# Down projection of a gated ConvFFN: seven block products for eight in five of six pieces, with block sums on GpSimd

## The chip, the core and the metric

The kernel runs on one core of a Trainium2 chip. The metric is device microseconds from the start to the end of one execution, median of 3 runs. The core has five engines with queues of their own: TensorE (PE, with a queue of weight loads beside it), VectorE (DVE), ScalarE (ACT), GpSimd (POOL) and SyncE (SP), which here issues the DMAs. They meet only at semaphores, which the kernel sets and waits for by hand.

## What is computed

One layer over 1024 latent tokens with a prefix of 256 context tokens: modulated RMSNorm, an input projection, a recurrent branch and a windowed attention branch, a merge, and then the gated ConvFFN with which this text is concerned:

```python
def conv_ffn(h, w_up, conv_w, conv_b, w_down):
    u = dwconv(h @ w_up, conv_w, conv_b, FFN_CONV_W // 2)
    a, v = jnp.split(u, 2, axis=-1)
    return (jax.nn.gelu(a) * v) @ w_down
...
x = x + g2 * conv_ffn(hx2, w_up[l], ffn_conv_w[l], ffn_conv_b[l], w_down[l])
return rms_norm(x, final_norm_w)
```

Here D_MODEL = 1024, SEQ = 1024 and D_FF = 3072. All values are float32.

## The kernel before

Everything is held transposed: channels on the 128 partitions, tokens along the free axis. A "row" is a tile of 128 channels by 1024 tokens, so the hidden layer has 24 gated rows (FC) and the output 8 rows (KC). Each float32 operand of a product is split in two: a high part in the fp32r format (`_hi`, a Copy on ACT) and the remainder (`_lo`, one subtraction on DVE or GpSimd that reads the operand and its high part from SBUF). A product is then three matmuls of 128x128 by 128x512 (`three`, lines 900 to 902): high by high, low by high, high by low.

The up projection makes the hidden rows in pairs (gate row and value row). Two of the 24 pairs are plain products, the other 22 (`fast_pair`, NWP = 22) use seven block products of four chunks each where plain ones would use eight (the tokens are cut into two halves of 512, the inner dimension into two, the gate and value rows are the third pair of blocks). One such pair is 84 matmuls. Beside them DVE makes the weight sums, the low parts and the sums of the products, runs the convolution taps and multiplies gate by value into the tile `ca` (L2576). SP then stores `ca` to the scratch tensor `ffn_row_scratch` in HBM (L635), because SBUF has no room for 24 rows. ACT writes the next row's centre tap into the same `ca`, and waits for that store.

The down projection reads those rows back in four pieces (PIECES) of six rows (PK). For each piece the eight output rows are made in turn: six chunks by two token halves by three matmuls. Its weights come through `wst`, one 384 KB block for each output row and piece (`dn_high`, `dn_low`), and the finished PSUM tile is scaled by the gate and added to the residual row `x1t` in one DVE instruction (`add_down`, L2638). PE waits in `down_begin` for the low weights and for the PSUM tile to be read, and in the outer loop for the low parts of the rows (`g_low`). GpSimd does nothing after the second norm.

After the last piece come the squares of the eight output rows (ACT `osq`, DVE `osum`, L2704, one pair per row in turn through one buffer), the reciprocal root, the transposes on PE (`out_turned`, L1364) and the stores.

The order on every engine is the order of the code; there is no scheduler. Loops of the up projection are hardware loops, the down projection is unrolled.

Of the kernel before, what the change touches and what calls it, by code (L numbers as in the profile page):

```python
# [5 lines left out]
P = 128  # L27
# [16 lines left out]
PK = 6  # L44
PIECES = FC // PK
ND = PIECES * KC
# [48 lines left out]
def build(nc, D, out):  # L95
# [166 lines left out]
    piece_at = [[B + 32768, HX + 16384, HX + 32768], [HX, B + 49152, HX + 49152]]  # L262
    g_at = [[piece_at[e][k // 2] + 8192 * (k % 2) for k in range(PK)] for e in range(2)]
    g_hi = [[sb(f"g_hi{e}{k}", g_at[e][k], [P, SEQ], f32r) for k in range(PK)] for e in range(2)]
    g_lo = [[sb(f"g_lo{e}{k}", g_at[e][k] + 4096, [P, SEQ], f32r) for k in range(PK)] for e in range(2)]
    g_in = [[sb(f"g_in{e}{k}", g_at[e][k] + 4096, [P, SEQ]) for k in range(PK)] for e in range(2)]
    dn_at = [(TB, TB + 3072), (TB + 6144, TB + 9216), (RING + 16384, RING + 19456), (TB + 12288, TB + 16384)]
    dn_hi = [sb(f"dn_hi{q}", dn_at[q][0], [P, PK, P], f32r) for q in range(4)]
    dn_lo = [sb(f"dn_lo{q}", dn_at[q][1], [P, PK, P], f32r) for q in range(4)]
    x1t = [sb(f"x1t{m}", (B + 65536 if m < 4 else B + 16384) + 4096 * (m % 4), [P, SEQ]) for m in range(KC)]  # L270
    otile = [sb(f"otile{t}", (B + 32768 if t < 4 else HX + 16384) + 4096 * (t % 4), [P, D_MODEL]) for t in range(XT)]
# [12 lines left out]
    g_d = nc.dram_tensor("ffn_row_scratch", [FC, P, SEQ], f32).ap()  # L284

    ctx = ExitStack()
    with ctx:
# [26 lines left out]
            "st_diag": ("vc_s", 2), "st_spread": ("mask_b", 2), "st_sum": ("k_lo_s", 1),  # L314
# [14 lines left out]
        up_loaded, g_stored, dn_loaded, g_loaded_k = x_loaded[0:2], x_loaded[2:4], x_loaded[4:6], wm_loaded[0:PK]  # L329
# [11 lines left out]
        def o_bank(t):  # L341

            return (acc[0][:, :], acc[1][:, :], gp[:, 0:SEQ], gp[:, SEQ:2 * SEQ])[t % 4]

# [115 lines left out]
        def _(sp):  # L460
# [182 lines left out]
            def load_dn(n):  # L643
                if n >= 2:
                    sp.wait_ge(S["dn_ready"], AT["dn_ready"] + n - 1)
                q, m = divmod(n, KC)
                sp.dma_start(wst[n % 2][:, 0:PK, :], w_dn[q, m]).then_inc(dn_loaded[n % 2], 16)

            def load_row(j):
                q, k = divmod(j, PK)  # L650
                sp.dma_start(g_in[q % 2][k][:, :], g_d[j]).then_inc(g_loaded_k[k], 16)

            def up_step(e, i):
# [5 lines left out]
                elif w == NWP - 1:  # L659
                    sp.wait_ge(S["fac_ready"], AT["fac_ready"] + 7 * w - 1)  # L660
                    sp.wait_ge(S["wsum_done"], AT["wsum_done"] + 4 * w)
                    load_dn(0)
                    load_dn(1)
                else:
                    for q in range(2):
                        sp.wait_ge(g_stored[q], GS_AT + 16 * (FC // 2 - 1))
                    for k in range(PK):
                        if k % 2 == 0:
                            sp.wait_ge(S["up_full"], AT["up_full"] + 7 * (NWP - 1) + k // 2 + 1)
                        load_row(k)  # L670
                store_row(e, i)

            up_pairs(sp, up_step)
            load_dn(2)
            load_dn(3)
            sp.wait_ge(S["up_full"], AT["up_full"] + 7 * NWP)
            for m in range(4):
                sp.dma_start(x1t[m][:, :], x1_d[m]).then_inc(S["x1_loaded"], 16)
            store_row(FC - 1, 0)
            for m in range(4, KC):  # L680
                sp.dma_start(x1t[m][:, :], x1_d[m]).then_inc(S["x1_loaded"], 16)

            for q in range(PIECES):
                ahead, more = PK * (q + 1), q + 1 < PIECES
                load_dn(KC * q + 4)
                load_dn(KC * q + 5)
                if more:
                    if q == 1:
                        for e in range(2):
                            sp.wait_ge(g_stored[e], GS_AT + 16 * (FC // 2))  # L690
                    if q:
                        sp.wait_ge(S["dn_full"], AT["dn_full"] + KC * q)
                    for k in range(PK):
                        load_row(ahead + k)
                load_dn(KC * q + 6)
                load_dn(KC * q + 7)
                if more:
                    for n in range(KC * (q + 1), KC * (q + 1) + 4):
                        load_dn(n)
                else:  # L700
                    sp.dma_start(fncol[:, :], D["final_norm_w"].rearrange("(k p) -> p k", p=P),
                                 allow_slow_non_contiguous=True).then_inc(S["fn_loaded"], 16)
# [13 lines left out]
        def _(pool):  # L716
# [174 lines left out]
            low_w(W_S6 + 1)  # L891


        @block.tensor
        def _(pe):
# [443 lines left out]
            def down_part(n, k, h):  # L1339
                q = n // KC  # L1340
                return three(o_bank(n)[:, HALF * h:HALF * (h + 1)], dn_hi[n % 4][:, k, :], dn_lo[n % 4][:, k, :],
                             g_hi[q % 2][k][:, HALF * h:HALF * (h + 1)], g_lo[q % 2][k][:, HALF * h:HALF * (h + 1)],
                             k == 0, k == PK - 1)

            def down_begin(n):
                pe.wait_ge(S["dn_ready"], AT["dn_ready"] + n + 1)
                if n >= 4:
                    pe.wait_ge(S["dn_added"], AT["dn_added"] + n - 3)
# [17 lines left out]

            for q in range(PIECES):
                for k in range(PK):
                    pe.wait_ge(S["f_lo_s"], AT["f_lo_s"] + PK * q + k + 1)
                    for n in range(KC * q, KC * q + 4):  # L1370
                        if k == 0:
                            down_begin(n)
                            if n < 4:
                                busy = ("u2_done", "c22_done", "c21_done", "c12_done")[n]
                                pe.wait_ge(S[busy], AT[busy] + NWP)
                        for h in range(2):
                            last = down_part(n, k, h)
                        if k == PK - 1:
                            last.then_inc(S["dn_full"], 1)
                for n in range(KC * q + 4, KC * (q + 1)):  # L1380
                    down_begin(n)
                    for h in range(2):
                        for k in range(PK):
                            if n == ND - 1 and h == 1 and k == 4:
# [6 lines left out]
                        if n == ND - 1 and h == 0:  # L1391
                            last.then_inc(S["dn_half"], 1)
# [9 lines left out]
        def _(act):  # L1402
# [514 lines left out]
            def dn_high(n):  # L1917
# [5 lines left out]
                if n == 3:  # L1923
                    act.wait_ge(S["fac_ready"], AT["fac_ready"] + 7 * NWP)
# [876 lines left out]
```

## Time and profile before

| | us |
|---|---|
| median of 3 runs (range) | 1796.97 (1795.78 to 1797.33) |
| span of the profiled execution, first to last instruction | 1793.2 |
| what lies around the span, against the median | 3.8 |
| PE busy | 1759.5 (98%) |
| DVE, ACT, POOL busy | 1217.6, 716.4, 551.6 |
| first matmul of the down projection, from the span's start | 1515.6 |

The profile shows one execution. Its own time as a run is not among the three, so the 3.8 us around its span are the difference to the median. In a timeline each row gives start and duration in us, the engine, the code line, the operation, the tile written, the tiles read with their shapes, and in brackets how long the engine stood idle before it and for whom. Rows by line give the shortest, median and longest duration in ns. Busy time of PE is modelled: a matmul of 512 columns is shown with 389 ns, but the next starts while it drains.

### The profile page before, as it was taken

Reading aid. Unit: us, or ns where it says so; the run is one execution under the profiler, and the core shown is the slowest. Engines: PE = TensorE matmul, PEld = TensorE weight load, DVE = VectorE, ACT = ScalarE, POOL = GpSimd, SP = SyncE. Lnnn points to the kernel's source line nnn. Section 1 sums busy time; section 2 is a strip of 40 time slices with the busy share of each in tenths; the row PEclk is TensorE's granted clock in tenths of the full one; section 3 lists DMA queues with packets and bytes.
Section 4 is the critical chain, followed back from the end, with each engine's and each line's share of the span. In section 5 each row is a group of like instructions: output and inputs, shape, how many; then the busy total and the mean of one; then the engine's idle time right before and its main releaser. Section 6 shows DMA issues by size and latency. Waiting matters only on the chain.

```text
span 1793.2 us, 23179 instructions
## 1 busy us (share of the span) xinstructions
PE 1759.5 (98%) x8348; PEld 1467.8 (82%) x8348; DVE 1217.6 (68%) x1377; ACT 716.4 (40%) x918; POOL 551.6 (31%) x261
## 2 busy tenths in 40 slices
PE   7999999999999999999999999999999999999998
PEld 5897888888788789877888878888888888888887
DVE  7978666669516487878217379999989988514425
ACT  5335556566101188840002135444444444302205
POOL 1036666766345476635446710000000000000000
PEclk9999999999999999999999999999999999999999
DMA  9230111111344200057215512222122224523212
GB/s 372 68 112 27 58 60 50 50 50 46 136 149 159 70 1 0 1 178 255 83 58 201 167 43 94 94 82 94 73 82 91 82 84 163 191 97 127 68 36 94
DMA packets 55570, 176.90 MB, mean 99 GB/s; under 512 B 11730, under 2 KB 12114, under 8 KB 54868
## 3 DMA queue, kind: packets, MB, share of 16 engines
q1 hardware_dynamic: 46388, 147.22, 23.2%
q10 hardware_dynamic: 9120, 28.84, 5.0%
q8 instruction: 40, 0.66, 0.1%
q14 instruction: 22, 0.18, 0.0%
HBM read 139.86 MB, written 30.93 MB: 95 GB/s over the span
## 4 chain that ended last, share of the span: by engine, by line
PE 82%; DVE 10%; DMA 4%; issue 2%; ACT 2%; SPq 0%; POOL 0%; ACTq 0%; DVEq 0%; POOLq 0%
PE acc L900 16%; PE acc L901 16%; PE acc L902 16%; PE gp L900 10%; PE gp L901 10%; PE gp L902 10%; DVE wg L2391 2%; PE acc L1196 1%; DMA wg<-in_mod_rest 1%; DVE wgr L2391 1%; DMA wst<-in_w_in 1%; DMA wgr<-in_mod_rest 1%; DVE hx_lo L2254 1%; DVE y_lo L2254 1%; DVE T_lo L2524 0%
## 5 line engine op out<-in xcount | busy, mean ns | idle before, releaser
L900 PE MATMUL acc<-hx_hi,whi_both 128*128 128x512 f32 x672 | 263.0, 391 | 3.4 <-ACT sg L1404 1.5
L901 PE MATMUL acc<-hx_lo,whi_both 128*128 128x512 f32 x672 | 261.9, 390 | 0.0
L902 PE MATMUL acc<-hx_hi,wlo_both 128*128 128x512 f32 x672 | 261.7, 389 | 0.0
L726 POOL TENSOR_TENSOR whi_both<-wst,ones 128x1024 fp32r<-128x1024 f32 x57 | 149.8, 2628 | 258.7 <-PE acc L902 230.2
L728 POOL TENSOR_TENSOR wlo_both<-wst,whi_both 128x1024 fp32r<-128x1024 f32 x57 | 178.3, 3129 | 4.5
L900 PEld LDWEIGHTS acc<-hx_hi,whi_both 128*128 128x128 f32 x672 | 126.2, 188 | 32.9 <-ACT sg L1404 2.7
L902 PEld LDWEIGHTS acc<-hx_hi,wlo_both 128*128 128x128 f32 x672 | 126.2, 188 | 26.6
L901 PEld LDWEIGHTS acc<-hx_lo,whi_both 128*128 128x128 f32 x672 | 126.3, 188 | 25.1
L900 PE MATMUL acc<-T_hi,fac_hi 128*128 128x512 f32 x264 | 102.9, 390 | 0.3 <-DVE fac_lo L2563 0.3
L902 PE MATMUL acc<-T_hi,fac_lo 128*128 128x512 f32 x264 | 102.8, 389 | 0.0
L901 PE MATMUL acc<-T_lo,fac_hi 128*128 128x512 f32 x264 | 102.7, 389 | 0.0
L1404 ACT ACTIVATE dn_hi<-wst 128x768 fp32r<-128x768 f32 x32 | 27.0, 844 | 182.0 <-PE acc L902 120.8
L2638 DVE SCALAR_TENSOR_TENSOR x1t<-acc,rest,x1t 128x1024 f32<-128x1024 f32 x16 | 20.5, 1280 | 101.5 <-PE acc L902 101.5
L900 PE MATMUL gp<-g_hi,dn_hi 128*128 128x512 f32 x192 | 74.9, 390 | 1.0 <-DVE dn_lo L2631 1.0
L901 PE MATMUL gp<-g_lo,dn_hi 128*128 128x512 f32 x192 | 74.8, 389 | 0.0
L902 PE MATMUL gp<-g_hi,dn_lo 128*128 128x512 f32 x192 | 74.8, 389 | 0.0
L900 PE MATMUL acc<-g_hi,dn_hi 128*128 128x512 f32 x192 | 74.7, 389 | 0.0
L902 PE MATMUL acc<-g_hi,dn_lo 128*128 128x512 f32 x192 | 74.7, 389 | 0.0
L901 PE MATMUL acc<-g_lo,dn_hi 128*128 128x512 f32 x192 | 74.7, 389 | 0.0
L1404 ACT ACTIVATE fac_hi<-wsum 128x512 fp32r<-128x512 f32 x88 | 51.8, 624 | 49.7 <-DVE wsum L2555 40.9
L902 PE MATMUL gp<-B_hi,fac_lo 128*128 128x512 f32 x176 | 68.5, 389 | 0.0
L900 PE MATMUL gp<-B_hi,fac_hi 128*128 128x512 f32 x176 | 68.5, 389 | 0.0
(385 smaller groups left out, 4647.3 us busy)
## 6 DMA issues: line engine op xcount, KB each, us to landing
wst<-in_w_in SPq DMA_DIRECT2D x43, 512.0 KB, 3.5
wst<-in_w_up SPq DMA_DIRECT2D x26, 512.0 KB, 4.1
wg<-in_mod_rest ACTq DMA_DIRECT2D x24, 512.0 KB, 5.0
ffn_row_scratch<-ca SPq DMA_DIRECT2D x24, 512.0 KB, 2.6
wst<-in_w_down SPq DMA_DIRECT2D x32, 384.0 KB, 3.1
g_in<-ffn_row_scratch SPq DMA_DIRECT2D x24, 512.0 KB, 7.4
wup<-in_w_up SPq DMA_DIRECT2D x22, 512.0 KB, 4.1
wmod<-in_mod_first SPq DMA_DIRECT2D x16, 512.0 KB, 15.3
```

Source lines behind the costliest of these rows:

```text
L726: nc.gpsimd.tensor_tensor(whi[s][:, 0:kc, :], wst[s][:, 0:kc, :], ones_of(kc), mult).then_inc(S["w_hi"], 1)
L728: nc.gpsimd.tensor_tensor(wlo[s][:, 0:kc, :], wst[s][:, 0:kc, :], whi[s][:, 0:kc, :], sub)\
L900: mm(out_ap, w_h, x_h, start=first, stop=False)
L901: mm(out_ap, w_h, x_l, start=False, stop=False)
L902: return mm(out_ap, w_l, x_h, start=False, stop=last)
L1196: last = nc.tensor.transpose(pt_bank(j)[:, P * h:P * (h + 1)], prob[kh][:, h, P * kb:P * (kb + 1)], ident[:, :])
L1404: return nc.scalar.activation(o, x, f, **kw)
L2254: v.tensor_tensor(dst[:, c, :], src[:, c, :], hi[:, c, :], sub).then_inc(S[lo_sem], 1)
L2391: v.scalar_tensor_tensor(out=src, in0=src, scalar=1.0, in1=row, op0=mult, op1=mult, accum_out=rest[:, j // KC, j % KC:j % KC + 1]).then_in ...
L2638: v.scalar_tensor_tensor(out=x1t[m][:, :], in0=o_bank(n), scalar=rest[:, 3, m:m + 1], in1=x1t[m][:, :], op0=mult, op1=add).then_inc(S["dn_ ...
```

## The change

The down projection is cut into six pieces of four gated rows (ROWS = 4). Five of them (FAST = 5) are computed as blocks of two by two by two: even and odd gated rows, the two token halves, and pairs of output rows (PAIRS = 4). For each piece and pair of output rows, which is called a step here (20 steps, r = 0 to 19, four to a piece, n = 0 to 3 within it), seven products `f` of two chunks each replace eight, 42 matmuls in all. Their operands are:

- seven tiles of gated rows (`op_in`), three read from `ffn_row_scratch`, four that are sums and differences of the halves of an even and an odd row. GpSimd makes these four during the up projection from `ca` (`even_row`, `odd_row`) and SP stores them to a new scratch tensor `ffn_sum_scratch`; ACT's next write of `ca` waits for GpSimd too (`turn_read`);
- seven weight tiles of 128x256 for each step (`dn_source`), three read as they are, four sums that GpSimd makes (`weight_rows`, tiles `dsum`, one set, so the next step's sums wait until the low parts of this step's weights are all made: `dn_ready`). High parts on ACT, low parts on DVE (`dn_low`, tiles `df_lo`, one set).

Low parts of the `op` tiles, one per product and piece, are 128x1024 subtractions: six of seven on GpSimd, two in each of the steps n = 1, 2, 3 of the piece before, the seventh on DVE in step n = 3 (`low_by_pool`). Of the first piece GpSimd makes three and DVE four. Of the last, plain piece GpSimd makes all four.

The products of a step are added up over the five pieces in SBUF (`total`, 28 tiles of 128x512), by one DVE instruction each that reads PSUM and SBUF (`add_product`; in the first piece a copy). When a pair's last product is in, GpSimd forms the four output blocks with seven additions (`join`), and DVE adds them to the residual with four instructions (`mix_rows`). The sixth piece is plain: eight output rows of four chunks each (`plain_half`), added as before by `add_down`.

```diff
+KAP = 2
+ROWS = 2 * KAP
+FAST = FC // ROWS - 1
+PAIRS = KC // 2
+NF = 7
+NPROD = FAST * PAIRS * NF
...
+        def low_by_pool(j, f):
+
+            return f < 3 if j == 0 else f < 6 if j < FAST else True
...
+        def dn_source(r, f):
+
+            gate, value = wdr[r % 2][:, 0, :, :, :], wdr[r % 2][:, 1, :, :, :]
+            return (gate[:, 0, :, :], dsum[1][:, :, :], dsum[2][:, :, :], dsum[0][:, :, :], gate[:, 1, :, :],
+                    value[:, 1, :, :], dsum[3][:, :, :])[f]
...
+                nc.gpsimd.tensor_tensor(turn[0][:, :], ca[:, HALF:SEQ], ca[:, 0:HALF], sub).then_inc(S["turn_made"], 1)
+                nc.gpsimd.tensor_scalar(turn[1][:, :], ca[:, HALF:SEQ], 1.0, None, mult).then_inc(S["turn_read"], 1)
...
+                nc.gpsimd.tensor_tensor(turn[2][:, :], ca[:, HALF:SEQ], turn[0][:, :], sub).then_inc(S["turn_made"], 1)
+                wait(pool, S["turn_read"], AT["turn_read"] + 2 * t + 1)
+                nc.gpsimd.tensor_tensor(turn[1][:, :], ca[:, HALF:SEQ], turn[1][:, :], sub).then_inc(S["turn_made"], 1)
+                wait(pool, S["turn_made"], AT["turn_made"] + 4 * t + 2)
+                wait(pool, S["turn_stored"], AT["turn_stored"] + 64 * t + 16)
+                nc.gpsimd.tensor_tensor(turn[0][:, :], ca[:, 0:HALF], turn[2][:, :], sub).then_inc(S["turn_made"], 1)
...
+            def weight_rows(r):
+
+                g0, g1 = (wdr[r % 2][:, 0, q, :, :] for q in range(2))
+                v0, v1 = (wdr[r % 2][:, 1, q, :, :] for q in range(2))
+                pool.wait_ge(dn_loaded[r % 2], DN_AT + 16 * (r // 2 + 1))
+                if r:
+                    pool.wait_ge(S["dn_ready"], AT["dn_ready"] + NF * r)
+                nc.gpsimd.tensor_tensor(dsum[0][:, :, :], v0, v1, add).then_inc(S["dsum_done"], 1)
+                nc.gpsimd.tensor_tensor(dsum[2][:, :, :], g0, v0, sub).then_inc(S["dsum_done"], 1)
...
+            for r in range(FAST * PAIRS):
+                j, n = divmod(r, PAIRS)
+                if r + 1 < FAST * PAIRS:
+                    weight_rows(r + 1)
+                if n:
+                    for f in (2 * n - 2, 2 * n - 1):
+                        if f in op_of(j + 1) and low_by_pool(j + 1, f):
+                            operand_low(j + 1, f)
+                if j == FAST - 1 and n:
+                    join(n - 1)
+            join(PAIRS - 1)
...
+            def down_product(s):
+                j, n, f = s // (NF * PAIRS), s // NF % PAIRS, s % NF
+                pe.wait_ge(S["dn_ready"], AT["dn_ready"] + s + 1)
...
+                    pe.wait_ge(S["dn_total"], AT["dn_total"] + s - 7)
...
+                for k in range(KAP):
+                    last = three(dn_bank(s), df_hi[f][:, k, :], df_lo[f][:, k, :], op_hi[j % 2][f][:, k, :],
+                                 op_lo[j % 2][f][:, k, :], k == 0, k == KAP - 1)
...
+            def dn_high(r, f):
+                if f in SUM_ORDER:
+                    act.wait_ge(S["dsum_done"], AT["dsum_done"] + 4 * r + SUM_ORDER[f])
...
+                if r:
+                    act.wait_ge(S["dn_full"], AT["dn_full"] + NF * (r - 1) + f + 1)
...
+            for r in range(FAST * PAIRS):
+                j, n = divmod(r, PAIRS)
+                for f in range(NF):
+                    add_product(NF * r + f)
+                    if r + 1 < FAST * PAIRS:
+                        dn_low(r + 1, f)
...
+                    elif n == PAIRS - 1 and f == 1 and 6 in op_of(j + 1):
+                        operand_low(j + 1, 6)
```

On GpSimd the queue of before ends with the second norm; these are rows near its end, and only one more square sum and one more low part follow them (names of waited semaphores in brackets, `whi_both` and `wlo_both` the parts of a weight, `ssum` a sum of squares):

```order
L726 TENSOR_TENSOR whi_both<-wst_71,ones 128x1024 [waits acc_full,w_loaded0]
L728 TENSOR_TENSOR wlo_both<-wst_71,whi_both 128x1024 [waits w_hi]
L880 TENSOR_TENSOR ssum<-ssum,sqb 128x1024 [waits ssx_done,sqx_done]
L726 TENSOR_TENSOR whi_both<-wst_72,ones 128x1024 [waits acc_full,w_loaded1]
L728 TENSOR_TENSOR wlo_both<-wst_72,whi_both 128x1024 [waits w_hi]
```

Now, in a step n = 1, 2 or 3 of the down projection, it holds four weight sums and two low parts. `lru_e` is the semaphore that `dn_ready` reuses, `x_loaded5` the weights' DMA, `b_done` is `dsum_done`, `hx_m_c` is `f_hi_s`, set by ACT's high parts:

```order
L985 TENSOR_TENSOR dsum_302<-wdr_301 128x256 [waits lru_e,x_loaded5]
L986 TENSOR_TENSOR dsum_304<-wdr_301 128x256
L988 TENSOR_TENSOR dsum_303<-dsum_302,wdr_301 128x256 [waits b_done]
L990 TENSOR_TENSOR dsum_305<-wdr_301,dsum_303 128x256 [waits b_done]
L995 TENSOR_TENSOR op_lo_278<-op_in_292,op_hi_264 128x1024 [waits hx_m_c]
L995 TENSOR_TENSOR op_lo_279<-op_in_293,op_hi_265 128x1024 [waits hx_m_c]
```

So GpSimd goes from nothing to six two-operand instructions in each of these steps, the first of which waits for DVE's seventh low part of the step before.

On DVE the down projection of before alternates an addition of a whole output row from PSUM with a low part of 128x768 weights (`k_full` is `dn_full`, `c_sig` is `dn_hi_s`):

```order
L2638 SCALAR_TENSOR_TENSOR x1t_303<-acc,rest,x1t_303 128x1024 [waits k_full]
L2631 TENSOR_TENSOR dn_lo_295<-wst_71,dn_hi_291 128x768 [waits c_sig]
L2638 SCALAR_TENSOR_TENSOR x1t_304<-acc,rest,x1t_304 128x1024 [waits k_full]
L2631 TENSOR_TENSOR dn_lo_296<-wst_72,dn_hi_292 128x768 [waits c_sig]
L2638 SCALAR_TENSOR_TENSOR x1t_305<-gp,rest,x1t_305 128x1024 [waits k_full]
```

Now it alternates the addition of one product of 128x512 with one low part of 128x256 for the same product of the next step (`scan_done` is `dn_total`):

```order
L2810 TENSOR_TENSOR total_333<-gp,total_333 128x512 [waits scan_done,k_full]
L2792 TENSOR_TENSOR df_lo_313<-wdr_300,df_hi_306 128x256 [waits c_sig]
L2810 TENSOR_TENSOR total_334<-acc,total_334 128x512 [waits scan_done,k_full]
L2792 TENSOR_TENSOR df_lo_314<-dsum_303,df_hi_307 128x256 [waits c_sig]
L2810 TENSOR_TENSOR total_335<-acc,total_335 128x512 [waits scan_done,k_full]
```

The second low part reads `dsum_303`, GpSimd's third weight sum; every addition behind it waits in DVE's queue.

## Rows read from the trace of the kernel before

**Rows 1.** The page: span, PE's busy time, POOL by slices, one matmul group of six.
```profile
span 1793.2 us, 23179 instructions
...
PE 1759.5 (98%) x8348; PEld 1467.8 (82%) x8348; DVE 1217.6 (68%) x1377; ACT 716.4 (40%) x918; POOL 551.6 (31%) x261
...
POOL 1036666766345476635446710000000000000000
...
L900 PE MATMUL gp<-g_hi,dn_hi 128*128 128x512 f32 x192 | 74.9, 390 | 1.0 <-DVE dn_lo L2631 1.0
```

**Rows 2.** Busy time by stretch: up projection, then down projection; columns by engine, count in brackets.
```profile
1350.00:1400.00 50.00, 50.00 (x223) 41.41 (x222) 46.48 (x61) 21.07 (x29) 0.00 (x0) 1.00 0.20 73
1600.00:1650.00 50.00, 50.00 (x222) 41.43 (x221) 23.89 (x22) 12.36 (x14) 0.00 (x0) 1.00 0.19 56
```

**Rows 3.** Timeline of PE: two matmuls of the down projection, 55 apart.
```profile
1609.97 0.39 PE L900 MATMUL acc<-g_hi,dn_hi 128*128 128x512 f32 x1
...
1622.43 0.39 PE L901 MATMUL acc<-g_lo,dn_hi 128*128 128x512 f32 x1
```

**Rows 4.** Timeline, DVE beside POOL near the second norm.
```profile
1028.50 2.40 POOL L726 TENSOR_TENSOR whi_both<-wst,ones 128x1024 fp32r<-128x1024 f32 x1 [3.66 <-PE acc L902]
...
1029.66 1.28 DVE L2404 TENSOR_TENSOR rest<-rest,pcol 128x24 f32<-128x24 f32 x1
```

**Rows 5.** Timeline, POOL and DVE in the merge.
```profile
863.90 2.41 POOL L726 TENSOR_TENSOR whi_both<-wst,ones 128x1024 fp32r<-128x1024 f32 x1 [5.15 <-PE acc L902]
866.38 3.26 POOL L728 TENSOR_TENSOR wlo_both<-wst,whi_both 128x1024 fp32r<-128x1024 f32 x1
...
863.82 1.22 DVE L2382 TENSOR_TENSOR sg<-acc,sg 128x1024 f32<-128x1024 f32 x1 [7.32 <-PE acc L902]
865.08 2.31 DVE L2385 TENSOR_TENSOR yq<-sg,t 128x1024 f32<-128x1024 f32 x1
```

**Rows 6.** Lines of POOL: ns shortest/median/longest of one instruction.
```profile
L763 POOL TENSOR_TENSOR si<-si,xc x8: 733/743/1992, 151.1 to 438.7; 128x256 f32<-128x256 f32 x8
...
L820 POOL TENSOR_TENSOR q_lo<-yq,q_hi x16: 1263/1297/1310, 606.2 to 754.1; 128x512 fp32r<-128x512 f32 x16
...
L880 POOL TENSOR_TENSOR ssum<-ssum,sqb x6: 2385/2394/2402, 984.0 to 1033.4; 128x1024 f32<-128x1024 f32 x6
```

**Rows 7.** Lines of DVE and ACT, same columns.
```profile
L2130 DVE SCALAR_TENSOR_TENSOR xc<-acc,pcol,xc x24: 1272/1283/1284, 105.0 to 390.2; 128x1023 f32<-128x1023 f32 x16, 128x1022 f32<-128x1022 f32 x8
L2130 DVE SCALAR_TENSOR_TENSOR xc<-gp,pcol,xc x24: 473/482/486, 118.3 to 384.5; 128x255 f32<-128x255 f32 x16, 128x254 f32<-128x254 f32 x8
...
L1404 ACT ACTIVATE fac_hi<-wsum x88: 610/632/636, 1093.1 to 1496.8; 128x512 fp32r<-128x512 f32 x88
...
L1404 ACT ACTIVATE dn_hi<-wst x32: 827/847/849, 1504.2 to 1748.9; 128x768 fp32r<-128x768 f32 x32
```

**Rows 8.** Timeline of DVE, the end of one pair of the up projection.
```profile
1373.70 1.22 DVE L2576 TENSOR_TENSOR ca<-ca,cv 128x1024 f32<-128x1024 f32 x1
1374.83 1.22 DVE L2599 TENSOR_TENSOR uu<-acc,u 128x1024 f32<-128x1024 f32 x1
1376.08 0.69 DVE L2602 TENSOR_TENSOR uv<-acc,uu 128x512 f32<-128x512 f32 x1
1376.69 1.89 DVE L2563 TENSOR_TENSOR fac_lo<-wsum,fac_hi 128x512 fp32r<-128x512 f32 x3
...
1382.48 0.69 DVE L2592 TENSOR_TENSOR ug<-gp,uu 128x512 f32<-128x512 f32 x1 [1.36 <-PE gp L902]
```

**Rows 9.** DMAs of the gated rows into `g_in`, 512 KB each.
```profile
DMA to landing us min/median/max: 3.6/7.4/12.9
```

**Rows 10.** Timeline: PE's first matmul of the down projection; DVE in the tail.
```profile
1515.56 0.39 PE L900 MATMUL acc<-g_hi,dn_hi 128*128 128x512 f32 x1
...
1759.06 1.23 DVE L2704 TENSOR_TENSOR osum<-osum,osq 128x1024 f32<-128x1024 f32 x1 [1.18 <-ACT osq L1404]
...
1774.21 0.75 DVE L2713 SCALAR_TENSOR_TENSOR x1t<-gp,rest,x1t 128x512 f32<-128x512 f32 x1 [0.61 <-PE gp L902]
```

More of the change, by code:

```diff
@@ L267, in build @@
[L267 to L271, printed above, removed]
+    op_at = [[B + 32768, B + 40960, HX + 16384, HX + 24576, HX + 32768, HX + 40960, HX],
+             [HX + 8192, B + 49152, B + 57344, HX + 49152, HX + 57344, B + 65536, B + 73728]]
@@ new lines, in build @@
+    op_hi = [[sb(f"op_hi{e}{f}", op_at[e][f], [P, KAP, HALF], f32r) for f in range(NF)] for e in range(2)]
+    op_lo = [[sb(f"op_lo{e}{f}", op_at[e][f] + 4096, [P, KAP, HALF], f32r) for f in range(NF)] for e in range(2)]
+    op_in = [[sb(f"op_in{e}{f}", op_at[e][f] + 4096, [P, KAP, HALF]) for f in range(NF)] for e in range(2)]
+    turn = [sb(f"turn{q}", (B + 28672, B + 30720, TB + 32768)[q], [P, HALF]) for q in range(3)]
+    wdr = [sb(f"wdr{q}", RING + 4096 * q, [P, 2, 2, KAP, P]) for q in range(2)]
@@ L272, in build @@
+    otile = [sb(f"otile{t}", otile_at[t], [P, D_MODEL]) for t in range(XT)]
     fncol = sb("fncol", HX + 32768, [P, KC])
@@ new lines, in up_step @@
+            def up_step(e, i):
+                w = 2 * i + e
+                if isinstance(w, int) and w > FC - ROWS:
+                    return
+                if e == 1:
+                    odd_row(i)
+                else:
+                    even_row(i + 1)
+            even_row(0)
+            up_pairs(pool, up_step)
+            weight_rows(0)
+            for f in range(3):
+                operand_low(0, f)
+            for r in range(FAST * PAIRS):
[8 more added lines that the diff above has]
+                    join(n - 1)
@@ new lines, in mix_rows @@
+            def mix_rows(n):
+                dve.wait_ge(S["e_done"], AT["e_done"] + NF * n + NF)
+                for m, blocks in ((2 * n, (4, 6)), (2 * n + 1, (5, 3))):
+                    for h in range(2):
+                        part = slice(HALF * h, HALF * (h + 1))
+                        v.scalar_tensor_tensor(out=x1t[m][:, part], in0=total[n][blocks[h]][:, :], scalar=rest[:, 3, m:m + 1],
+                                               in1=x1t[m][:, part], op0=mult, op1=add).then_inc(S["x1_mixed"], 1)
@@ L2655, in up_step @@
                 product_of(w)
+                if not more:
+                    for f in range(4):
+                        dn_low(0, f)
                 bottom_right(e, i)
```

438 lines of the change are left out of this document (275 added, 163 removed).

## The prediction

> **What bounds the kernel now.** I read the page first: PE is busy for 1759.5 of 1793.2 us, and the slices of POOL show it idle in the last 16 of 40 [rows 1]. The busy times by stretch then tell the two stages apart: PE is busy without a gap in both, but beside it DVE has 46.5 of 50 us in the up projection and 23.9 of 50 in the down projection, GpSimd nothing in either [rows 2]. So the down projection is bound by PE alone, the up projection by PE with DVE 7% behind it. Matmuls start 12.46 / 55 = 0.2265 us apart [rows 3]; the six groups of 192 [rows 1] are 1152 matmuls, 261 us.
>
> Last I looked at what the trace shows where DVE and GpSimd work at once, because the change brings GpSimd into both stages. A DVE instruction of 24 columns, with both inputs in SBUF, begins at 1029.66 and takes 1.28 us; it ends at 1030.94, and the GpSimd instruction that was running ends at 1030.90 [rows 4]. Another of 1024 columns takes 2.31 us; the GpSimd instruction in its way ends 1.23 us after it began, and the remaining 1.08 us are its own work. GpSimd's next one, begun at 866.38, takes 3.26 us for 2.39: now it waits for DVE. But an instruction with one input in PSUM takes 1.22 us beside the same GpSimd instruction [rows 5]. So the two take turns, a whole instruction at a time, whenever DVE reads two tiles in SBUF; additions from PSUM go free.
>
> The Trainium skill has this as a rule (SBUF — State Buffer, section "Who interferes with whom"): a VectorE instruction with two SBUF inputs and a GpSimd instruction that reads SBUF exclude each other, and the later one waits for the earlier to finish. The same page (section "A bandwidth-pool intuition that's wrong") names the other idea, that both would go on at a reduced rate. By the rule the sum below is 1832 us, by the other idea the first rival's 1772. Rows 4 speak for the rule: 24 columns would not take 1.28 us at any shared rate.
>
> **The change part by part.** *Matmuls.* 20 steps of 42 and eight plain rows of 24 are 1032, 120 fewer: -27.2 us. A step is 42 x 0.2265 = 9.51 us of PE, and the 20 are 190 us.
>
> *Prices.* GpSimd: 0.74 us for 256 columns, 1.30 for 512, 2.39 for 1024 [rows 6]. DVE: three instructions of 512 columns start 0.60 us apart [rows 8], and 768 columns more cost 0.80 us [rows 7], so 0.33 us for a weight's low part of 256 and 1.13 for one of 1024. An addition of a product counts as 0.60, one of a whole row or a tap as 1.20 (1283 ns less the same overlap) [rows 7], a mixing instruction as 0.67, from 0.75 [rows 10]. ACT: 0.42 us for 256 columns, from 0.63 for 512 and 0.85 for 768 [rows 7]. A semaphore between engines counts as 0.1 us, from 866.38 against 863.90 + 2.41 [rows 5].
>
> *One step with n = 1 or 2.* GpSimd's sums for the next step wait for DVE's seventh low part of this step; call that moment 0. Sums 1 and 2 end at 0.84 and 1.91, with DVE's first low part between them; sum 3 ends at 2.65. ACT takes its high part until 3.17, but sum 4 has begun by then and ends at 3.49, so DVE's second low part runs until 3.82. Then GpSimd starts the first low part of 1024, until 6.21. DVE adds a product (free) and its third low part stands until 6.21, and runs to 6.54. The second of 1024 lasts to 8.93, DVE's fourth low part to 9.26. Three more additions with low parts, 0.93 each, end at 12.05. That is the earliest moment at which the next step's sums begin: 12.05 us against PE's 9.51. DVE alone would need 7 x 0.93 = 6.5 us.
>
> *The other steps.* With n = 0 there is nothing of 1024: 3.82 + 5 x 0.93 = 8.5 us; here ACT also waits for the next tiles, which need 7.4 us to land in the median [rows 9] and could make it 10. With n = 3 DVE has a low part of 1024 itself, in turn with GpSimd's: 13.8 us. A piece is 8.5 + 24.1 + 13.8 = 46.4 us against 38.1. In the first piece the last row's taps and product (four of 1.2 us, one of 1.13, between GpSimd's) make steps 0 and 1 10.9 and 16.8 us: 53.5. In the fifth the joins begin, seven additions of 1.30 us each: in step 17 three of them stand in DVE's way (14.2 us), the other four hold up the next sums, and step 18 takes 19.6; with step 16 that is 42.3. Nineteen steps: 53.5 + 3 x 46.4 + 42.3 = 235 us. The first moment 0 lies some 3.5 us after PE's first product (estimate, 2 to 5: a low part of 1024, perhaps behind one on GpSimd, and one of 256).
>
> *Plain piece and tail.* GpSimd has four joins of the second pair and two whole sets left, 18 additions, some 30 us with DVE's turns. DVE meanwhile has seven additions of products and three low parts (8.7 us), four mixing instructions behind a join each (7.9), two output rows with their low weights (4.8), four more mixing instructions (7.9), a row and a low part (1.8), eight mixing instructions without joins (5.4), and a row with its low part (1.8): 38.3 us, when PE could have been at its eighth row. The squares follow at 2.41 us a row, 1.23 and 1.18 of waiting [rows 10], 15.2 us for seven, and three more row additions, 3.6: the last row's first half begins 57 us after the last moment 0. From there the old kernel has 1793.2 - 1774.2 = 19.0 us to the end [rows 10]; six matmuls that stood in between (1.4) are gone: 17.6.
>
> *Block sums in the up projection.* After the product into `ca` DVE has 1.9 us of additions from PSUM, then three low parts [rows 8]. In an even row GpSimd's two instructions delay these by at most 1.0 us, in an odd row the second and third by 1.0 and 1.3. That is 3.3 us in two pairs, and DVE stands idle for 1.36 us in each [rows 8], 2.7 together. I take nothing; the bounds are 0 and, with all five in the way, 38 us. The next write of `ca` comes over 8 us later and is not reached. The added stores lie in DMA engines that are 20% busy [rows 2].
>
> *Sum.* Down projection's start at 1515.6 [rows 10] + 3.5 + 235 + 57 + 17.6 = 1828.7 us of span. With the 3.8 us that lie between the old span and the old median: **1832 us**, 35 more than before. If the fewer matmuls were all, it would be 1770.
>
> **The rivals.**
>
> 1. *PE stays the bound.* The two engines' turns in a piece add up to 16 x 0.74 + 6 x 2.39 + 28 x 0.33 + 1.13 = 36.6 us, less than PE's 38.1, and a low part is made most of a step before PE needs it. If both went on at a shared rate, or the order fell out well, only the matmuls would count: -27.2 and some 2 us of start, 1772. Against it: rows 4 and 5, and that sums, high part and low part follow one another in every step, so that nothing of GpSimd's can be moved ahead.
> 2. *The long subtractions cost half.* If each of 1024 stopped DVE for 0.9 us instead of 1.8, a step were 10.3, a piece 42 us, the nineteen steps 210, and the tail with fewer joins in the way 50: 1515.6 + 3.5 + 210 + 50 + 17.6 + 3.8 = 1800, about as before. No row shows such a half.
> 3. *The up projection is slowed too.* If all five GpSimd instructions stop DVE for their whole 1.3 us, two pairs of rows need 6.5 - 2.7 = 3.8 us more, ten times: 38 us on top, 1870. It decides from the point at which DVE's idle 1.36 us are used up. Against it: the first of each row meets DVE at additions from PSUM.
>
> **How the numbers follow.** Forecast 0.65, with its own range from 1812 (steps of 11.2 us) to 1852 (n = 0 at 10 us, and a longer tail). First rival 0.14, second 0.12, third 0.09. A difference under 0.2% (3.6 us) can't be told from none. Faster: the first rival and a quarter of the second, 0.17; same 0.05, out of the second; slower 0.78. The range from 1790 to 1860 leaves out most of the first rival and the third, about 2 in 10.
>
> **What the new profile would show.** For the forecast: PE at about three quarters busy in the down projection, waiting for `dn_lo`'s successor `df_lo` in gaps of 1 to 2 us; low parts of 256 on DVE with a shortest duration near 0.42 us and many over 1 us; four weight sums and two of 1024 on GpSimd every 12 us; PE's first plain matmul near 1757 instead of 1706; the tail waiting for DVE. In the up projection still 19.0 us for a pair (84 x 0.2265) and no waits of PE. Wrong if PE shows no gaps in the steps (first rival), if `df_lo` takes 0.42 us throughout, or if the first matmul of the down projection comes more than 10 us after 1515.6 (third).

## The result and the profile after

The changed kernel takes 1854.34 us (median of 4 runs, 1852.44 to 1857.69), the kernel before, run beside it, 1796.38 us (1795.39 to 1797.33): a ratio of 1.0323, with a 95% interval of 1.0308 to 1.0337. The forecast was 1832 us. The profiled execution has a span of 1852.5 us, against 1793.2.

From the page: busy time by engine, and POOL in 40 slices, against [rows 1].

```profile
PE 1765.9 (95%) x8228; PEld 1458.5 (79%) x8228; DVE 1380.9 (75%) x1609; ACT 747.8 (40%) x1049; POOL 816.0 (44%) x452
...
POOL 1046766674355566455456301212112124656690
```

The 120 matmuls are gone (8348 to 8228), and DVE and POOL are both busier. The down projection is no longer full; the waits and the busy times by stretch show it (us in total, times, longest; then busy us by engine as in [rows 2], the last three numbers being the granted share of TensorE's clock, the busy share of the DMA engines and GB/s).

```profile
POOL dsum L985 <- DVE df_lo L2792: 83.2, 17, 8.3
...
PE acc L1041 <- DVE df_lo L2792: 20.2, 10, 5.1
PE gp L1041 <- DVE df_lo L2792: 14.9, 8, 3.9
```
```profile
1600.00:1650.00 50.00, 45.34 (x191) 36.38 (x190) 41.95 (x62) 16.97 (x36) 28.25 (x22) 0.97 0.40 144
```

PE starts 191 matmuls in these 50 us where the old kernel started 222 [rows 2], and what it waits for is DVE's low parts of the weights. One step with n = 1 shows why. This is the timeline of DVE and POOL, from one moment 0 to the next:

```profile
1606.88 0.74 POOL L985 TENSOR_TENSOR dsum<-wdr 128x256 f32<-128x256 f32 x1 [7.31 <-DVE df_lo L2792]
...
1609.27 0.74 POOL L990 TENSOR_TENSOR dsum<-wdr,dsum 128x256 f32<-128x256 f32 x1
1609.68 0.62 DVE L2792 TENSOR_TENSOR df_lo<-dsum,df_hi 128x256 fp32r<-128x256 f32 x1 [1.18 <-ACT df_hi L1551]
1609.97 5.14 POOL L995 TENSOR_TENSOR op_lo<-op_in,op_hi 128x1024 fp32r<-128x1024 f32 x2
1610.21 0.68 DVE L2810 TENSOR_TENSOR total<-acc,total 128x512 f32<-128x512 f32 x1
1610.82 2.04 DVE L2792 TENSOR_TENSOR df_lo<-dsum,df_hi 128x256 fp32r<-128x256 f32 x1
1612.78 0.68 DVE L2810 TENSOR_TENSOR total<-acc,total 128x512 f32<-128x512 f32 x1
1613.38 2.02 DVE L2792 TENSOR_TENSOR df_lo<-dsum,df_hi 128x256 fp32r<-128x256 f32 x1
...
1615.91 0.41 DVE L2792 TENSOR_TENSOR df_lo<-wdr,df_hi 128x256 fp32r<-128x256 f32 x1
...
1618.33 0.74 POOL L985 TENSOR_TENSOR dsum<-wdr 128x256 f32<-128x256 f32 x1 [3.22 <-DVE df_lo L2792]
```

A low part of the same size takes 0.41 us when GpSimd is idle and 2.04 and 2.02 us when one of GpSimd's two long subtractions is running; the addition from PSUM between them takes its 0.68 us in either case. A step is 11.45 us, where PE needs 9.51.

In the up projection, the products into `ca` on DVE: first three rows of the kernel before, then three of after.

```profile
1242.17 1.22 DVE L2576 TENSOR_TENSOR ca<-ca,cv 128x1024 f32<-128x1024 f32 x1
1260.50 1.22 DVE L2576 TENSOR_TENSOR ca<-ca,cv 128x1024 f32<-128x1024 f32 x1
1278.83 1.22 DVE L2576 TENSOR_TENSOR ca<-ca,cv 128x1024 f32<-128x1024 f32 x1
```
```profile
1272.09 1.22 DVE L2737 TENSOR_TENSOR ca<-ca,cv 128x1024 f32<-128x1024 f32 x1
1292.49 1.22 DVE L2737 TENSOR_TENSOR ca<-ca,cv 128x1024 f32<-128x1024 f32 x1
1311.11 1.22 DVE L2737 TENSOR_TENSOR ca<-ca,cv 128x1024 f32<-128x1024 f32 x1
```

Before, they come 18.33 us apart until 1278.83 and 19.04 from 1297.54 on: DVE begins this stage behind PE, catches up by 0.71 us a pair, and from then on waits for PE. So 18.33 is DVE's need for a pair when it doesn't wait for PE; 0.85 us of it is a wait for ACT's last high part. After, they are 20.40 and 18.62 us apart in turn, up to the end of the stage: DVE never catches up.

### The profile page after: what moved, and what is told of

It reads as the page before. It is cut to its first block, busy times and chain, and to the rows that moved or that the text cites. A ratio compares the mean times of both kernels' runs of the same rounds, so it can differ in the third digit from the quotient of the medians.

```text
span 1852.5 us, 24240 instructions
## 1 busy us (share of the span) xinstructions
PE 1765.9 (95%) x8228; PEld 1458.5 (79%) x8228; DVE 1380.9 (75%) x1609; ACT 747.8 (40%) x1049; POOL 816.0 (44%) x452
## 4 chain that ended last, share of the span: by engine, by line
PE 51%; DVE 28%; issue 10%; DMA 3%; POOL 3%; ACT 3%; DVEq 1%; SPq 0%; ACTq 0%; POOLq 0%
PE acc L1041 11%; PE acc L1042 10%; PE acc L1043 10%; PE gp L1041 5%; PE gp L1043 5%; PE gp L1042 5%; DVE fac_lo L2724 4%; DVE df_lo L2792 2%; DVE ca L2699 2%; PE acc L1337 2%; DVE ca L2737 2%; DVE cv L2728 2%; DVE total L2810 1%; DVE uu L2760 1%; DVE x1t L2817 1%
## 5 line engine op out<-in xcount | busy, mean ns | idle before, releaser
L962 POOL TENSOR_TENSOR turn<-ca 128x512 f32<-128x512 f32 x11 | 14.3, 1299 | 217.2 <-DVE ca L2737 160.8
L2724 DVE TENSOR_TENSOR fac_lo<-wsum,fac_hi 128x512 fp32r<-128x512 f32 x88 | 80.1, 948 | 17.2 <-ACT fac_hi L1551 17.2
L2792 DVE TENSOR_TENSOR df_lo<-dsum,df_hi 128x256 fp32r<-128x256 f32 x80 | 72.6, 910 | 26.7 <-ACT df_hi L1551 26.7
L995 POOL TENSOR_TENSOR op_lo<-op_in,op_hi 128x1024 fp32r<-128x1024 f32 x31 | 82.9, 2695 | 20.6 <-ACT op_hi L1551 20.6
L969 POOL TENSOR_TENSOR turn<-ca,turn 128x512 f32<-128x512 f32 x10 | 13.0, 1301 | 152.9 <-DVE ca L2737 152.9
L1551 ACT ACTIVATE df_hi<-dsum 128x256 fp32r<-128x256 f32 x80 | 28.7, 406 | 126.6 <-POOL dsum L988 125.8
L1041 PE MATMUL gp<-op_hi,df_hi 128*128 128x512 f32 x144 | 61.3, 426 | 19.3 <-DVE df_lo L2792 14.9
L1551 ACT ACTIVATE cv<-uv,pcol 128x1024 f32<-128x1024 f32 x23 | 28.6, 1244 | 125.9 <-DVE uv L2776 125.9
L1041 PE MATMUL acc<-op_hi,df_hi 128*128 128x512 f32 x136 | 56.8, 418 | 20.2 <-DVE df_lo L2792 20.2
L1042 PE MATMUL gp<-B_lo,fac_hi 128*128 128x512 f32 x176 | 68.5, 389 | 0.0
```

The source lines that it names most:

```text
L995: nc.gpsimd.tensor_tensor(op_lo[j % 2][f][:, :, :], op_in[j % 2][f][:, :, :], op_hi[j % 2][f][:, :, :], sub)\
L1041: mm(out_ap, w_h, x_h, start=first, stop=False)
L1042: mm(out_ap, w_h, x_l, start=False, stop=False)
L1551: return nc.scalar.activation(o, x, f, **kw)
L2724: v.tensor_tensor(fac_lo[f][:, :, :], fac_source(e, f), fac_hi[f][:, :, :], sub).then_inc(S["fac_ready"], 1)
L2792: v.tensor_tensor(df_lo[f][:, :, :], dn_source(r, f), df_hi[f][:, :, :], sub).then_inc(S["dn_ready"], 1)
```

## The experiments

Theory: an instruction of GpSimd that reads SBUF and one of DVE with two inputs in SBUF take turns, in all the places where the kernel is late. The rivals were the order of the queues (sums, high part, low part, and GpSimd's long instructions in between), the added waits and stores, and transfers. In each diff `...` stands for unchanged code.

**Up projection: the sums made short.** All five are cut in this way.

```diff
-nc.gpsimd.tensor_tensor(turn[0][:, :], ca[:, HALF:SEQ], ca[:, 0:HALF], sub)
+nc.gpsimd.tensor_tensor(turn[0][:, 0:8], ca[:, HALF:HALF + 8], ca[:, 0:8], sub)
...
```


> The five GpSimd instructions per two hidden rows that make the block sums in the up projection are cut from 512 to 8 columns; their places, waits and stores stay (the sums are then not the right ones). Theory (taking turns): these instructions hold up DVE's low parts, so the pair period goes from 19.31/19.72 us in turn back to 19.04, the first pair of the up projection starts near 1096 instead of 1098.6, the first product of the down projection near 1520 instead of 1531.6 (the 3.8 us for GpSimd's three operand low parts at the start stay), and the median falls by 10 to 12 us to about 1843. Rival (the added stores, or ACT's wait for GpSimd before it may overwrite ca): all of that is still there, so the pair period stays near 19.5 and the median near 1854.

Measured: 1839.82 us (1839.32 to 1840.81), 14.5 less than after. The products into `ca` are 18.32 and then 19.04 us apart again, as before, and the first product of the down projection comes at 1519.55 instead of 1531.56. The cost is that of the five instructions themselves; the waits and stores, which stayed, cost nothing that can be seen: the 4.0 us by which this kernel's down projection still starts later than before are there at the first product into `ca` already. The 3.8 us at the start, which were expected to stay, went too: DVE came to its last addition `top_left` at 1516.87 instead of 1530.73, before PE asked for that bank.

**Order of SP's queue.**

```diff
             load_dn(2)
+            load_dn(3)
             store_row(FC - 1, 0)
             ...
-            load_dn(3)
```


> Only the order of two entries in SP's queue changes: the weights of step 3 are loaded before the store of the last gated row, not behind it. Theory: the second step of the down projection (22.0 us between the first weight sums of two steps) was long because GpSimd waited 13.0 us for these weights; it falls to the forecast's 16.8, and the median by 5 us to about 1849. Rival: the taps and the product of the last row in that step hold DVE as long anyway; the step falls by less than 2 us and the median stays within 2 us of 1854.

Measured: 1848.44 us (1847.47 to 1849.42), 5.9 less, and the second step falls from 21.97 to 16.00 us. In after the queue stood thus (timeline; SP's row is the store that waits for the last row's product):

```profile
1563.65 1.21 DVE L2737 TENSOR_TENSOR ca<-ca,cv 128x1024 f32<-128x1024 f32 x1
...
1564.89 0.36 SPq L658 DMA_DIRECT2D ffn_row_scratch<-ca  x1
...
1565.82 1.23 SPq L688 DMA_DIRECT2D wdr<-in_w_down  x2
1571.91 0.73 POOL L985 TENSOR_TENSOR dsum<-wdr 128x256 f32<-128x256 f32 x1 [12.99 <-DMA wdr<-in_w_down]
```

The load stood behind a store that stood behind a product at the end of DVE's queue for that step. These 6 us came back.

**GpSimd held as long, without reading,** from the second piece on. `blank` is the tile `op_lo[j % 2][f]`; the waits between the three memsets are left out here.

```diff
-nc.gpsimd.tensor_tensor(op_lo[j % 2][f][:, :, :], op_in[j % 2][f][:, :, :], op_hi[j % 2][f][:, :, :], sub)\
-    .then_inc(S["op_lo_pool"], 1)
+nc.gpsimd.memset(blank, 0.0).then_inc(S["blank_set"], 1)
...
+nc.gpsimd.memset(blank[:, 0, :], 0.0).then_inc(S["blank_set"], 1)
...
+nc.gpsimd.memset(blank, 0.0).then_inc(S["op_lo_pool"], 1)
```


> From the second piece on, each GpSimd low part of 1024 columns (2.57 us) is replaced by three memsets of about 2.6 us together: GpSimd is held as long and in the same place of its queue, but reads nothing in SBUF (the low parts are then zero). Theory (taking turns): DVE's low parts that follow the first two of a step take 0.33 to 0.45 us, steps n = 1 and 2 fall from 11.45 us to PE's 9.5 to 9.8, n = 3 from 13.1 to about 10.3, a piece from 46.5 to 40 or less, and the time by about 25 to 30 us. Rival (queue order: sums, high part and low part one after another, with the next sums behind the long instructions in GpSimd's queue): the steps stay at 11 us or more, since GpSimd's queue is as long as before.

Measured: 1816.05 us (one run), 38 less, more than the 25 to 30 expected; the memsets also replace the long subtractions for the last, plain piece. DVE and POOL in this kernel, then the busy times of the stretch:

```profile
1619.53 0.96 POOL L1000 MEMSET op_lo<- 128x1024 f32 x1
1619.97 0.41 DVE L2800 TENSOR_TENSOR df_lo<-dsum,df_hi 128x256 fp32r<-128x256 f32 x1
...
1620.54 0.53 POOL L1002 MEMSET op_lo<- 128x512 f32 x1
1620.90 0.41 DVE L2800 TENSOR_TENSOR df_lo<-wdr,df_hi 128x256 fp32r<-128x256 f32 x1
```
```profile
1600.00:1650.00 50.00, 50.00 (x222) 41.39 (x221) 40.89 (x81) 24.81 (x52) 38.95 (x50) 1.00 0.37 127
```

GpSimd is busy for 38.95 of 50 us, more than in after (28.25), and the low parts beside it take 0.41 us. PE is full, with 222 matmuls. The order of the queues is the same in both kernels; what GpSimd reads is not. This is what the Trainium skill says (SBUF — State Buffer, section "Who interferes with whom"): such a VectorE instruction collides with a GpSimd instruction that reads SBUF, not with one that only writes it. The runs agree, 0.41 us against 2.04.

**Two sets of sums.**

```diff
+                dsum = dsum2[r % 2]
...
-                    pool.wait_ge(S["dn_ready"], AT["dn_ready"] + NF * r)
+                    pool.wait_ge(S["dn_ready"], AT["dn_ready"] + NF * (r - 1))
```


> The weight sums get a second set of tiles, so that GpSimd can make the sums of a step while DVE still takes the low parts of the step before; nothing else changes. Theory (taking turns): the chain sums, high part, low part is gone but the turns stay: 4 x 0.74 + 2 x 2.57 + 7 x 0.33 = 10.4 us of turns in a step n = 1 or 2, so these go from 11.45 to 10.4 to 11.0, a piece from 46.5 to about 43, the median by 13 to 17 us to about 1839. Rival (it is the chain that makes the steps long): every step falls to PE's 9.5 us, a piece to 38 to 39, and the median by 35 us or more to below 1820.

The second set lies where one residual row was loaded, so that load moves behind the steps. Measured: 1827.24 us (1825.29 to 1828.42), 27 less: between the two. Of the four steps of a piece three fall to 8.7 to 10.6 us, the one with n = 0, in which ACT waits for tiles, rises to 12.6 to 13.5. DVE and POOL in a step of this kernel:

```profile
1618.47 0.41 DVE L2797 TENSOR_TENSOR df_lo<-wdr,df_hi 128x256 fp32r<-128x256 f32 x1
1618.50 0.98 POOL L993 TENSOR_TENSOR dsum<-dsum,wdr 128x256 f32<-128x256 f32 x1
1618.80 0.68 DVE L2815 TENSOR_TENSOR total<-gp,total 128x512 f32<-128x512 f32 x1
1619.40 0.41 DVE L2797 TENSOR_TENSOR df_lo<-dsum,df_hi 128x256 fp32r<-128x256 f32 x1
...
1620.38 5.17 POOL L1000 TENSOR_TENSOR op_lo<-op_in,op_hi 128x1024 fp32r<-128x1024 f32 x2
```

A sum now waits for the end of DVE's low part and then runs beside the addition from PSUM: 0.98 us for GpSimd, nothing for DVE. The turns are still there, but I had added up all of them, and four of the six GpSimd instructions of a step cost no turn once they needn't come before the first low part. So the single set of tiles was a cause of its own: the long steps needed both, the turns and the order that one set forces.

**Loads in portions.** The first part is SP's loop, the second ACT's.

```diff
-                if r % PAIRS == 0 and r // PAIRS < FAST:
...
-                    for f in op_of(j):
-                        load_operand(j, f)
...
+                    for f in ((0, 1, 2), (3, 4), (5, 6))[n]:
+                        if f in op_of(j):
+                            load_operand(j, f)
...
-                    if f == 3:
+                    if f == NF - 1:
                         for k in ((0, 1), (2, 3), (4, 5, 6), ())[n]:
```


> Two sets of weight sums and the earlier load of step 3's weights together, and the next piece's tiles loaded in three portions (three, two, two) over the steps n = 0 to 2 instead of seven at once, with ACT taking their high parts at the end of a step instead of in its middle. Theory: with two sets the steps n = 1 to 3 are at PE's pace already, and the steps n = 0 (12.6 to 13.5 us) are long because ACT stands 5.6 us before a tile that has not landed; they fall to 9.5 to 10.5, so that with the 6 us of the load order the median comes to about 1807 (1804 to 1812). Rival: these steps are long because GpSimd waits 5 us for the weights of the next step; that stays, and the median is 1820 or more.

Measured: 1813.78 us (1813.03 to 1816.08); it has the two sets and the new load order as well. The four steps of a piece take 8.4 to 10.7 us, a piece 37.7 to 39.5 us, where PE needs 38.1. In the steps that were long both waits are gone, ACT's for a tile and GpSimd's for weights, so the run alone does not part the theory from its rival. The trace with two sets does: there ACT's wait of 5.61 us for a tile ends at 1595.76, the load of the weights goes out only at 1603.60, behind the low parts that this wait holds up, and GpSimd has them at 1607.95. So the tiles came first. The time is 2 us above the range that was expected.

**The up projection's sums beside PSUM.**

```diff
-nc.gpsimd.tensor_scalar(turn[1][:, :], ca[:, HALF:SEQ], 1.0, None, mult).then_inc(S["turn_read"], 1)
+act_of(turn[1][:, :], ca[:, HALF:SEQ], ACT.Copy).then_inc(S["turn_read"], 1)
...
+wait(pool, S["fac_ready"], AT["fac_ready"] + 14 * t + 11)
 nc.gpsimd.tensor_tensor(turn[1][:, :], ca[:, HALF:SEQ], turn[1][:, :], sub).then_inc(S["turn_made"], 1)
...
+wait(pool, S["fac_ready"], AT["fac_ready"] + 14 * t + 13)
 nc.gpsimd.tensor_tensor(turn[0][:, :], ca[:, 0:HALF], turn[2][:, :], sub).then_inc(S["turn_made"], 1)
```


> As the kernel with the loads spread, and in the up projection: ACT instead of GpSimd makes the copy of the even row's half, GpSimd's second and third sum of an odd row wait until DVE comes to additions that read PSUM, and DVE takes the two additions top_left and bottom_left one behind the other. Theory (turns): four sums that lie beside additions from PSUM cost DVE nothing, the pair period goes from 19.5 back to PE's 19.04, the product of row 22 comes 12 to 16 us earlier, and the median is 12 to 15 us under the one before it, about 1793. Rival (the cost lies in the added waits and stores of the sums): no change, since waits are added and none is taken away.

Not in the diff: DVE takes one low part of the weights behind both additions, as expected above, and one low part of the first piece's rows later. Measured: 1799.86 us (10 runs, 1795.95 to 1800.80), 13.9 less for all of this together. An odd row of this kernel, DVE and POOL:

```profile
1340.93 1.22 DVE L2778 TENSOR_TENSOR uu<-acc,u 128x1024 f32<-128x1024 f32 x1
1341.36 1.29 POOL L970 TENSOR_TENSOR turn<-ca,turn 128x512 f32<-128x512 f32 x1 [17.74 <-DVE ca L2755]
1342.18 0.69 DVE L2781 TENSOR_TENSOR uv<-acc,uu 128x512 f32<-128x512 f32 x1
1342.79 1.89 DVE L2742 TENSOR_TENSOR fac_lo<-wsum,fac_hi 128x512 fp32r<-128x512 f32 x3
1344.59 0.68 DVE L2788 TENSOR_TENSOR ug<-gp,p 128x512 f32<-128x512 f32 x1
1344.86 1.29 POOL L973 TENSOR_TENSOR turn<-ca,turn 128x512 f32<-128x512 f32 x1 [2.21 <-DVE fac_lo L2742]
```

The three low parts take 1.89 us again, as in [rows 8]; in after they took 3.97 beside the second and third sum (from 1353.15). Waits were added and the stage became faster, which speaks against added waits as the cost; how much of the gain is due to where the sums lie, to the copy moved to ACT and to DVE's new order wasn't separated.

**Joins on DVE,** one behind each product of the next step.

```diff
-nc.gpsimd.tensor_tensor(t[o][:, :], t[a][:, :], t[b][:, :], add).then_inc(S["e_done"], 1)
+v.tensor_tensor(t[o][:, :], t[a][:, :], t[b][:, :], add).then_inc(S["e_done"], 1)
```


> As the kernel before it, and the 28 additions that join the totals are on DVE (0.60 us each), one behind each product of the following step, instead of on GpSimd (1.30 us each, 1.73 in the trace). Theory (turns): a join on GpSimd stops a DVE instruction with two inputs in SBUF for longer than DVE needs for the join itself; the steps 17 to 19 fall from 17.8 us to 11 or 12 and the median by 5 to 12 us to about 1785. Rival (GpSimd's joins lie beside DVE's other work and cost little): DVE has 17 us more to do in the tail, in which it is the engine that is waited for, and the median rises by 5 us or more.

Measured: 1799.07 us (1797.37 to 1802.15), 0.8 less: no difference, which neither side had expected. Two more kernels cut the joins to 8 columns, where they were and on DVE:

```diff
-nc.gpsimd.tensor_tensor(t[o][:, :], t[a][:, :], t[b][:, :], add)
+nc.gpsimd.tensor_tensor(t[o][:, 0:8], t[a][:, 0:8], t[b][:, 0:8], add)
```


> As the kernel with the changes in the up projection, with GpSimd's 28 joins cut from 512 to 8 columns (the sums are then not the right ones). It tells what the joins cost where they are. Theory: the tail waits for DVE, and each join on GpSimd (median 1.63 us) stops DVE for about as long as DVE would need for the join itself, 0.6 us; without them the median falls by 12 to 17 us, from 1799.9 to about 1785. Rival (the joins on GpSimd lie beside DVE's other work, and moving them to DVE gained nothing because DVE was not waited for): it falls by less than 5 us.

> As the kernel with the joins on DVE, with these 28 cut from 512 to 8 columns (the sums are then not the right ones). Theory: they cost 28 x 0.5 us = 14 us less what lies in DVE's idle time, so that this kernel comes within 3 us of the one with short joins on GpSimd, about 1785. Rival (in the steps 17 to 19 DVE has room for them, only the last seven are on the path): the median falls by 3 to 6 us.

Measured: 1791.84 us (1789.79 to 1794.76) and 1794.22 us (1791.80 to 1798.49), 8.0 and 4.9 less than with whole joins. That is less than the 12 to 17 and the 14 expected; on DVE it is what the rival said (3 to 6). With short joins on GpSimd the first plain matmul comes at 1718.87 and the span ends at 1790.2, 71.3 us later; with whole joins it was 1723.81 and 1798.3, 74.5 us. So the joins lengthen the tail by 3 us only. Of the 8.1 us between these two executions another 2.1 lie ahead of the down projection, whose first product comes at 1517.61 and 1519.75, where both kernels are alike; that leaves 2.8 for the steps. So on GpSimd the joins cost some 6 us by the traces, about as much as on DVE, which fits that moving them changed nothing. Of the 71.3 us, PE's 180 matmuls up to the last row's first half are 40.8, and 22.6 follow them.

**Copies on ACT.**

```diff
-v.tensor_copy(total[n][f][:, :], dn_bank(s)).then_inc(S["dn_total"], 1)
+act_of(total[n][f][:, :], dn_bank(s), ACT.Copy).then_inc(S["dn_total"], 1)
```


> As the kernel before it, and the 28 copies of the first piece's products from PSUM are on ACT instead of DVE. Theory: in the first piece DVE is what PE waits for (the last row's taps and product lie there); 4.2 us less in a step bring steps 0 and 1 from 10.8 and 16 us to about 9.5 and 12, and the median falls by 4 to 8 us. Rival: ACT, with high parts and gelu in order behind each copy, is late with the weights' high parts, and nothing is won (within 2 us).

Measured: 1791.65 us (8 runs, 1788.84 to 1794.52), 7.4 less, as expected; by GpSimd's sums two steps of the first piece fall from 11.6 and 16.6 to 9.1 and 12.2 us. It has all the changes before it, and is the version that beats both kernels, the one before by little: 0.9971 of its time, 95% interval 0.9961 to 0.9982. Its busy times by stretch:

```profile
1620.00:1660.00 40.00, 40.00 (x178) 33.15 (x177) 39.02 (x59) 18.70 (x37) 31.32 (x24) 1.00 0.42 145
...
1700.00:1740.00 40.00, 35.89 (x143) 28.37 (x144) 39.82 (x59) 5.65 (x12) 5.85 (x3) 0.91 0.25 80
1740.00:1770.00 30.00, 23.58 (x105) 19.19 (x103) 23.17 (x28) 17.75 (x19) 0.00 (x0) 0.93 0.00 0
```

In the steps PE is full. From 1700 to 1770 it starts 248 matmuls where 309 would fit at 0.2265 us: 13.8 us, with DVE full until 1740. So of the 27.2 us that the fewer matmuls are worth, this version keeps about 5.

## Why the prediction was right, and where it was off

The kernel is slower, as forecast, and the mechanism held; the span came out 24 us above the sum, nearly all of it ahead of the second piece. By its terms, on the profiled span:

| term | forecast | measured |
|---|---|---|
| first product of the down projection | 1515.6 | 1531.6 |
| to the first moment 0 (1539.20) | 3.5 | 7.6 |
| first piece | 53.5 | 57.3 |
| pieces two to four | 139.2 | 140.5 |
| fifth piece, to the end of the last low part (1777.6) | 42.3 | 40.7 |
| to the last row's first half (1831.14) | 57 | 53.5 |
| from there to the end | 17.6 | 21.3 |
| span | 1828.7 | 1852.5 |

*Turns between DVE and GpSimd.* Right, and shown: with the memsets PE starts 222 matmuls in those 50 us again, as in [rows 2], and the low parts of 256 run from 0.41 to over 2 us, as the prediction had asked for. Of the 140, 24 take more than 1 us, and 23 of these 1.95 us or more; at the second rival's half price, 0.9 us, they would take about 1.3. A low part stands for as long as the subtraction in its way has left, which is not the first rival's shared rate either.

*The steps.* A piece was forecast at 46.4 us and is 46.45, 47.45 and 46.59. This is better than its parts: n = 1 and 2 take 11.45 us for 12.05, in the main because the sums end 3.13 us after moment 0 and not 3.49; n = 0 takes 10.4 to 11.4 for 8.5, near the bound of 10 that the prediction gave for ACT's wait for tiles. The two errors cancel, which is luck. The sentence that "nothing of GpSimd's can be moved ahead" was true of one set of sums only; a second set took 27 us off.

*The first piece.* The second step was 21.97 us for 16.8. The prediction counted the taps and the product, and missed that the next weights' load stood behind the store of that product in SP's queue; with the load ahead the step is 16.0.

*Block sums in the up projection, taken at nothing.* This step failed. By the prediction's own test (first matmul of the down projection more than 10 us after 1515.6) the third rival is there, at less than half its price. The sums cost DVE 2.4 us in two pairs (39.02 for 36.66), less than the 3.3 I had allowed. But the room for them was not the 1.36 us for which DVE stood idle in one pair; it was 19.04 - 18.33 = 0.71 us a pair. The two differ because a DVE that comes later in a pair no longer waits for PE but waits for ACT's last high part, 0.6 to 0.9 us in each pair of after. Two pairs now need 39.02 us where PE needs 38.08; ten times that difference is 9.4 us. The last up pair begins 11.6 us later than before, 2.6 of which lie ahead of all changed code (the first low part of the second norm is at 1050.0 instead of 1047.4); the other kernels here have 1.5 to 4.0 of this too. Of the 2.6, 0.7 are there at 1039; the rest arises while the granted clock of TensorE is lower, on average 0.57 from 1044 to 1050 against 0.74 before. No experiment tried it.

*Start of the down projection.* 4 us more than the estimate, and 3.8 us of waiting for the bank in front of it. Behind PE's first product DVE still has four low parts of 1024 columns to make, where the estimate counted one. And GpSimd's three long subtractions stop DVE's queue, with the addition behind it that PE waits for (DVE, POOL, PE):

```profile
1525.63 7.41 POOL L995 TENSOR_TENSOR op_lo<-op_in,op_hi 128x1024 fp32r<-128x1024 f32 x3 [20.64 <-ACT op_hi L1551]
...
1527.14 3.67 DVE L2792 TENSOR_TENSOR df_lo<-wdr,df_hi 128x256 fp32r<-128x256 f32 x2
1530.73 0.68 DVE L2770 TENSOR_TENSOR ug<-gp,p 128x512 f32<-128x512 f32 x1
...
1531.56 0.76 PE L1041 MATMUL gp<-op_hi,df_hi 128*128 128x512 f32 x1 [3.77 <-DVE ug L2770]
```

An addition from PSUM goes free of GpSimd itself, but not of its own queue.

*The tail.* 74.9 us from the last low part to the end, for 74.6; its two parts are 3.5 us shorter and 3.7 us longer than forecast, so this too is luck. It was priced as 18 joins in DVE's way; the short joins show that in the improved kernel all 28 are 8 us of the whole time at most, and that most of the tail is there without them. The end, from the last row's first half on, is longer because TensorE has the lower clock there. These are the first transposes of the output in the kernel before and after, and the stretch around them in after:

```profile
1777.45 0.96 PE L1364 MATMUL acc<-ident,x1t 128*128 128x128 f32 x7
```
```profile
1835.19 1.73 PE L1519 MATMUL acc<-ident,x1t 128*128 128x128 f32 x7
...
1833.00:1840.00 7.00, 6.51 (x31) 6.54 (x32) 1.64 (x3) 1.38 (x2) 0.00 (x0) 0.50 0.13 50
```

PE had stood idle for 9.06 us before these, waiting for DVE; its granted clock is 0.50 (1.2 of 2.4 GHz), where it was 1.00 in the kernel before (1776 to 1780). From the end of DVE's `osq` to its first output tile it is 5.5 us for 3.0. That is 2.5 of the 3.7 us; the other 1.2 are the six matmuls, priced at 1.4, whose removal saved next to nothing, since DVE was busy beside them. This is read from the traces; no experiment kept the clock up.

## What to carry to other kernels

Before GpSimd is given work beside DVE, list what DVE reads at that moment: beside additions from PSUM it is free, beside an instruction with two inputs in SBUF DVE waits for what is left of it. A change whose core is a wait that holds GpSimd back until DVE comes to such additions made this kernel faster, and a second set of tiles let the same instructions find their place by themselves. In this kernel the room on DVE could be read from the period that it keeps while it is catching up, not from its idle time; and a load needed soon does not belong behind a store in the same queue.

## What the hardware showed that I had not expected

- A GpSimd sum of 256 columns, begun while DVE's low part runs, takes 0.98 us for 0.74, and DVE loses nothing: the one that comes second pays. Where GpSimd comes first, the low part pays the rest of a long subtraction, 1.6 us. The Trainium skill says the same (SBUF — State Buffer, section "Who interferes with whom": issue order, not the shape of the operation, decides who blocks).
- GpSimd's memset of 1024 columns takes 0.96 us, its subtraction of as many 2.57 in the steps; DVE runs beside the first as if alone.
- Behind a wait of 9.06 us for DVE, PE took 1.73 us for seven transposes, at a granted clock of 0.50; in the kernel before, where PE had no such wait, it took 0.96 at 1.00.
